# Thirteen tile buffers from the start, a smaller first load, and a bounded number of loads under way

**Profiler page.** How to read it: one execution, slowest core, us unless ns; L and a number is a source line. 1 busy time by engine, 2 the same in 40 slices (tenths; PEclk the granted TensorE clock), 3 DMA queues, 4 the chain that set the end, 5 groups by cost and what they waited for, 6 DMA issues and landing times.

```text
span 703.9 us, 8348 instructions; the slowest of 8 cores (695.1 to 703.9 us)
## 1 busy us (share of the span) xinstructions
PE 660.0 (94%) x3073; PEld 433.9 (62%) x3073; DVE 593.4 (84%) x782; ACT 529.0 (75%) x683; POOL 0.9 (0%) x7
## 2 busy tenths in 40 slices
PE   3899999999999999979999999999999989898983
PEld 2456688669869755545565756666666555455652
DVE  3678953987789999769899989999999887888998
ACT  3689855785677777687897879788888777777883
POOL 0000000000000000000000000000000000000000
PEclk9989999889989898878888988888888988989898
DMA  8999999998599999999999999999999999999970
GB/s 252 339 343 340 344 332 333 343 341 279 159 304 306 341 342 344 345 331 343 344 340 342 333 343 338 340 345 340 338 339 342 342 331 344 339 338 342 337 255 34
DMA packets 31525, 225.35 MB, mean 320 GB/s; under 512 B 3507, under 2 KB 3507, under 8 KB 4539
## 3 DMA queue, kind: packets, MB, share of 16 engines
q1 hardware_dynamic: 31485, 224.83, 94.6%
HBM read 224.29 MB, written 0.52 MB: 319 GB/s over the span
## 4 chain that ended last, share of the span: by engine, by line
PE 56%; DMA 24%; DVE 15%; ACT 3%; issue 1%; SPq 1%; ACTq 0%; DVEq 0%
PE ps L980 53%; DMA raw<-w_all 24%; DVE w_lo L563 10%; DVE ff L769 2%; ACT w_hi L323 2%; SPq L287 1%; PE ps L1006 1%; PE ps L1067 1%; DVE z_stat L792 0%; DVE z L790 0%; PE ps L1034 0%; PE ps L1059 0%; DVE least L623 0%; PE ps L1015 0%; DVE z L889 0%
## 5 line engine op out<-in xcount | busy, mean ns | idle before, releaser
L563 DVE TENSOR_TENSOR w_lo<-raw,w_hi 128x1024 fp32r<-128x1024 f32 x424 | 501.0, 1220 | 74.6 <-ACT w_hi L323 72.8
L323 ACT ACTIVATE w_hi<-raw 128x1024 fp32r<-128x1024 f32 x424 | 437.0, 1057 | 121.9 <-PE ps L980 78.1
L980 PE MATMUL ps<-w_hi,x_hi 128*66 128x512 f32 x352 | 149.6, 425 | 2.8 <-issue 2.0
L980 PE MATMUL ps<-w_hi,x_lo 128*66 128x512 f32 x352 | 148.7, 422 | 0.0
L980 PE MATMUL ps<-w_lo,x_hi 128*66 128x512 f32 x352 | 119.2, 423 | 2.9 <-DVE w_lo L563 2.9
L980 PE MATMUL ps<-w_hi,ext_hi 128*68 128x512 f32 x160 | 68.2, 426 | 12.5 <-ACT w_hi L323 12.5
L980 PEld LDWEIGHTS ps<-w_lo,x_hi 128*66 128x66 f32 x352 | 51.6, 150 | 43.0 <-DVE w_lo L563 9.0
L980 PEld LDWEIGHTS ps<-w_hi,x_hi 128*66 128x66 f32 x352 | 52.7, 150 | 39.1 <-issue 4.6
L980 PEld LDWEIGHTS ps<-w_hi,x_lo 128*66 128x66 f32 x352 | 52.9, 150 | 34.6 <-issue 1.2
L980 PE MATMUL ps<-w_hi,ext_lo 128*68 128x512 f32 x160 | 67.5, 422 | 0.0
L980 PE MATMUL ps<-w_lo,h_t 128*128 128x512 f32 x176 | 60.3, 426 | 5.5 <-DVE w_lo L563 4.9
(11 more groups left out here) (165 smaller groups left out, 550.7 us busy)
## 6 DMA issues: line engine op xcount, KB each, us to landing
raw<-w_all SPq DMA_DIRECT2D x202, 1024.0 KB, 27.7
raw<-x_scores SPq DMA_DIRECT2D x4, 1024.0 KB, 27.4
raw<-x_sums SPq DMA_DIRECT2D x4, 1024.0 KB, 16.6
raw<-w_all SPq DMA_DIRECT2D x4, 512.0 KB, 19.3
consts<-const_in SPq DMA_DIRECT2D x1, 840.0 KB, 13.4
ext_raw<-x_ext_t SPq DMA_DIRECT2D x1, 544.0 KB, 5.7
x_rows<-x_tok SPq DMA_DIRECT2D x1, 528.0 KB
out<-z SPq DMA_DIRECT2D x2, 256.0 KB, 2.0
```

The lines of the kernel that those rows point to most:

```text
L323: act.activation(w_hi[s][:, :], raw[SLOT[n]][:, HW * (i % 2):HW * (i % 2) + HW], ACT.Copy).then_inc(half_hi, 1)
L563: dve.tensor_tensor(w_lo[s][:, :], raw[SLOT[n]][:, HW * (i % 2):HW * (i % 2) + HW], w_hi[s][:, :].bitcast(F32), ALU.subtract).then_inc(hal ...
L980: return pe.matmul(dst, left, right, start=start, stop=stop)
```

**Starting point.**

| what | value |
|---|---|
| time, median of 3 runs | 699.53 us (695.97 to 717.12) |
| span of the profiled execution, slowest core | 703.9 us (cores 695.1 to 703.9) |
| PE busy | 660.0 us, 94% |
| DVE busy | 593.4 us, 84% |
| ACT busy | 529.0 us, 75% |
| DMA | 225.35 MB, mean 320 GB/s |
| granted TensorE clock, median of each die | 0.891 and 0.860 |
| chain that ended last | PE 56%, DMA 24%, DVE 15%, ACT 3% |

**Task.**

```python
proj = x @ w_in                       # 2048 x 7176
splits = b, c, h (1024 each), q, k, v, o (1024 each), gates (8)
y_conv = b * causal_dwconv(c * h, w_sc_conv)
hm = mlstm(q, k, v, gates)            # 4 heads of 256
hm = sigmoid(o) * head_layer_norm(hm, mh_gain)
x = layer_norm(alpha * x + concat(y_conv, hm) @ w_out, ln1_g, ln1_b)
hid = causal_dwconv(x @ w_up, w_ffn_conv) + b_ffn_conv     # 2048 x 11264
val, gate = split(hid)
ff = (silu(gate) * val) @ w_down      # 5632 x 2048
x = layer_norm(alpha * x + ff, ln2_g, ln2_b)
```

**Patch.**

- The tile ring has 13 buffers up to tile 72 and 17 from tile 73. The room comes from the DMA scratch space, which goes from its default to 64 bytes (the arrays began at byte 16512, the buffers begin at 192 now), and from smaller arrays: x rows are loaded straight into `z`, and `z`, `hn`, `hid_tok` and `z2` lie over data that are no longer used.
- The constants lose `ones` and `head_rows`, 0.33 MB, which GpSimd and VectorE now write on the chip. The last scores tile is loaded as half a tile (0.5 MB); its other 64 columns of each block are copied from `ext_raw`.
- x rows are loaded by two DMAs of ScalarE's queue, behind half 13 of the last conv group, and no longer by SyncE.
- The ln2 rows are loaded spread over all partitions (1 MB) behind the last tile, in four parts; before, 32 KB were loaded and spread by four matmuls and four copies of ScalarE ahead of the ffn.
- From tile 100, SyncE waits ahead of tile n for the landing of tile n-4, from tile 150 for that of n-3.

```diff
@@ -89,24 +89,20 @@
-RAW, EARLY, LATE, LAST, SPLIT = 7, 4, 4, 2, 4
-SLOTS = RAW + EARLY + LATE + LAST
-EARLY_TO = (CC // 2 + 1, OUT // 2 + 6, V // 2 - 4, N_TILES)
-LATE_FROM, LAST_FROM = OUT // 2 + 5, OUT // 2 + 12
-FROM = [0] * RAW + [0] * EARLY + [LATE_FROM] * LATE + [LAST_FROM] * LAST
-TO = [N_TILES] * RAW + list(EARLY_TO) + [N_TILES] * (LATE + LAST)
+RAW, LATE, SPLIT = 13, 4, 4
+SLOTS = RAW + LATE
+LATE_FROM = OUT // 2 + 9
 SLOT = []
 for _n in range(N_TILES):
-    _free = [k for k in range(SLOTS) if FROM[k] <= _n < TO[k]]
+    _free = range(RAW if _n < LATE_FROM else SLOTS)
     SLOT.append(min(_free, key=lambda k: (max((m for m in range(_n) if SLOT[m] == k), default=-1), k)))
-EARLY_LAST = [max(m for m in range(EARLY_TO[e]) if SLOT[m] == RAW + e) for e in range(EARLY - 1)]
 USES = [SLOT[1:n + 1].count(SLOT[n]) for n in range(N_TILES)]
 BEFORE = [max((m for m in range(n) if SLOT[m] == SLOT[n]), default=None) for n in range(N_TILES)]
 CONST, CONSTS = {}, 0
-for _name, _rows, _shape in (("ident", P, (P,)), ("order", EXT, (2, EXT)), ("tri", P, (P,)), ("ones", P, (P,)),
-                             ("causal", P, (TOK,)), ("head_rows", HEADS, (HEADS, P)), ("wg", P, (KD, 8)), ("bg", P, (8,)),
+for _name, _rows, _shape in (("ident", P, (P,)), ("order", EXT, (2, EXT)), ("tri", P, (P,)),
+                             ("causal", P, (TOK,)), ("wg", P, (KD, 8)), ("bg", P, (8,)),
                              ("valid", P, (WB,)), ("halo", P, (1,)), ("cw", P, (8, 3)), ("gain", P, (8,)),
                              ("ln1_c", P, (2, KD)), ("fc", P, (2 * NF, 4)), ("eps", P, (2,))):
     CONST[_name] = (_rows, _shape, CONSTS)
@@ -116,15 +112,17 @@
     CONSTS += -(-_size // 8) * 8
-WR = 16512
-RA = WR + (RAW - 2) * TW * 4 + SPLIT * 2 * HW * 4
+LN2_PARTS = ((0, 96), (96, 111), (111, 118), (118, P))
+SCRATCH = 64
+WR = SCRATCH + 128
+RA = WR + 7 * TW * 4 + SPLIT * 2 * HW * 4
 RT = RA + 34816
 RB = RT + 2 * TW * 4
-RC = RB + 32768
+RC = RB + 4 * TW * 4
 SBUF_END = 229368
-def build(nc, x_ext_t, x_tok, x_scores, x_sums, w_all, const_in, ln2_small, out):
+def build(nc, x_ext_t, x_tok, x_scores, x_early, x_sums, w_all, const_in, ln2_rep, out):
     ctx = ExitStack()
     with ctx:
         def at(name, shape, offset, dt=F32):
@@ -133,24 +131,16 @@
         def sem(name):
             return ctx.enter_context(nc.semaphore(name))
-        raw_at = [WR + 8192 * i for i in range(RAW - 2)] + [RT, RT + 8192]
-        raw_at += [RB + 8192 * i for i in range(EARLY)] + [RA + 8192 * i for i in range(LATE)]
-        raw_at += [RC + 8192 + 8192 * i for i in range(LAST)]
+        raw_at = [WR + 8192 * i for i in range(7)] + [RT + 8192 * i for i in range(6)]
+        raw_at += [RA + 8192 * i for i in range(LATE)]
         raw = [at(f"raw{i}", [P, TW], offset) for i, offset in enumerate(raw_at)]
-        w_hi = [at(f"w_hi{i}", [P, HW], WR + 8192 * (RAW - 2) + 8192 * i, F32R) for i in range(SPLIT)]
-        w_lo = [at(f"w_lo{i}", [P, HW], WR + 8192 * (RAW - 2) + 8192 * i + 4096, F32R) for i in range(SPLIT)]
+        w_hi = [at(f"w_hi{i}", [P, HW], WR + 8192 * (7 + i), F32R) for i in range(SPLIT)]
+        w_lo = [at(f"w_lo{i}", [P, HW], WR + 8192 * (7 + i) + 4096, F32R) for i in range(SPLIT)]
         qg_hi = at("qg_hi", [P, KD, HT + 8], RA, F32R)
         qg_lo = at("qg_lo", [P, KD, HT + 8], RA + 17408, F32R)
         u_hi = at("u_hi", [P, KD, HT], RA, F32R)
         u_lo = at("u_lo", [P, KD, HT], RA + 16896, F32R)
-
-        x_rows = at("x_rows", [TOK, D], RB)
-        z = at("z", [TOK, D], RB + 8192)
-        hn = at("hn", [TOK, W_ML], RB + 16384)
-        hid_tok = [[at(f"hid_tok{i}{s}", [TOK, 512], RB + 4096 * i + 2048 * s) for s in range(2)] for i in range(2)]
-        ln2_rows = at("ln2_rows", [P, 2, D // 2], RB + 16384)
-        z2 = at("z2", [P, D // 2], RB + 8192)
         ext_hi = at("ext_hi", [P, KD, EXT], RC, F32R)
         ext_lo = at("ext_lo", [P, KD, EXT], RC + 4352, F32R)
@@ -160,6 +150,10 @@
         ext_raw = at("ext_raw", [P, KD, EXT], RC + 21120)
         probs = at("probs", [P, WB, HT], RC + 21120)
         p_lo = at("p_lo", [P, WB, HT], RC + 8704, F32R)
+        hn = at("hn", [TOK, W_ML], RC + 8704)
+        z = at("z", [TOK, D], RC + 12928)
+        hid_tok = [[at(f"hid_tok{i}{s}", [TOK, 512], RC + 12928 + 4096 * i + 2048 * s) for s in range(2)] for i in range(2)]
+        z2 = at("z2", [P, D // 2], RC + 12928 + 4096)
         h_t = at("h_t", [P, 4 * RING, 2, OWN], RC, F32R)
         c_t = at("c_t", [P, 4, EXT], RC + 25472)
         prod = at("prod", [P, 4, EXT], RC + 26560)
...
@@ -183,11 +177,12 @@
             columns = consts[0:rows, first:first + size]
             return columns.rearrange("p (a b) -> p a b", a=shape[0]) if len(shape) == 2 else columns
-        ident, order, tri, ones, causal, head_rows = (
-            const(n) for n in ("ident", "order", "tri", "ones", "causal", "head_rows"))
+        ident, order, tri, causal = (const(n) for n in ("ident", "order", "tri", "causal"))
         wg, bg, valid_c, halo_c, cw, gain_c, ln1_c, fc, eps = (
             const(n) for n in ("wg", "bg", "valid", "halo", "cw", "gain", "ln1_c", "fc", "eps"))
-        GA = CO + 4 * CONSTS
+        ones = at("ones", [P, P], CO + 4 * CONSTS)
+        head_rows = at("head_rows", [HEADS, HEADS, P], CO + 4 * CONSTS + 512)
+        GA = CO + 4 * CONSTS + 2560
         gate = at("gate", [P, WB, 8], GA)
         f_abs = at("f_abs", [P, WB, HEADS], GA + 128)
         log_f = at("log_f", [P, WB, HEADS], GA + 192)
...
@@ -264,7 +259,7 @@
                 first_s, first_u = S // 2, U // 2
                 if first_s <= n < first_s + 4:
-                    return x_scores[n - first_s]
+                    return x_scores[n - first_s] if n < first_s + 3 else x_early
                 if first_u <= n < first_u + 4:
                     return x_sums[n - first_u]
                 return w_all[n - 4 * (n >= first_s) - 4 * (n >= first_u)]
@@ -272,17 +267,19 @@
             def load(n):
                 if n == LATE_FROM:
                     sp.wait_ge(half_done, CC)
-                if n == LAST_FROM:
-                    sp.wait_ge(half_done, OUT)
-                    sp.wait_ge(conv_turned, 6)
                 if BEFORE[n] is not None:
                     sp.wait_ge(half_lo, 2 * BEFORE[n] + 2)
+                if n >= 100:
+                    landed = n - (4 if n < 150 else 3)
+                    sp.wait_ge(raw_in[SLOT[landed]], 16 * USES[landed])
                 if n in (0, N_TILES - 1):
                     end_in = first_in if n == 0 else last_in
                     for part in range(2):
                         cols = slice(HW * part, HW * part + HW)
                         sp.dma_start(raw[SLOT[n]][:, cols], tile(n)[:, cols]).then_inc(end_in[part], 16)
+                elif n == S // 2 + 3:
+                    sp.dma_start(raw[SLOT[n]][:, 0:HW], tile(n)).then_inc(raw_in[SLOT[n]], 16)
                 else:
                     sp.dma_start(raw[SLOT[n]][:, :], tile(n)).then_inc(raw_in[SLOT[n]], 16)
@@ -290,13 +287,10 @@
             for n in range(N_TILES):
                 if n == 2:
                     sp.dma_start(consts[:, :], const_in).then_inc(consts_in, 16)
-                if n == CC // 2 + 2:
-                    sp.wait_ge(half_lo, 2 * EARLY_LAST[0] + 2)
-                    sp.dma_start(x_rows[:, :], x_tok).then_inc(x_in, 16)
-                if n == OUT // 2 + 9:
-                    sp.wait_ge(y_turned, 2)
-                    sp.dma_start(ln2_in[:, :], ln2_small).then_inc(ln2_in_ready, 16)
                 load(n)
+            sp.wait_ge(half_done, UP_END[PAIRS - 1, 1] + 1)
+            for first, end in LN2_PARTS:
+                sp.dma_start(ln2_rows[first:end, :, :], ln2_rep[first:end, :, :]).then_inc(ln2_in, 16)
             for c in range(2):
                 sp.wait_ge(out_ready, c + 1)
                 sp.dma_start(out[:, 512 * c:512 * c + 512], z2[:, 512 * c:512 * c + 512]).then_inc(stored, 16)
@@ -308,6 +302,7 @@
             pool.memset(turned[:, :, :], 0.0).then_inc(filled, 1)
             pool.memset(least[0][:, :], 0.0).then_inc(filled, 1)
             pool.memset(least[1][:, :], 0.0).then_inc(filled, 1)
+            pool.memset(ones[:, :], 1.0).then_inc(filled, 1)
         @block.scalar
@@ -320,6 +315,12 @@
                     act.wait_ge(raw_in[SLOT[n]], 16 * USES[n])
                 if i >= SPLIT:
                     act.wait_ge(half_done, i - SPLIT + 1)
+                if n == S // 2 + 3:
+                    hi = w_hi[s][:, :].rearrange("p (k t) -> p k t", k=8)
+                    early = raw[SLOT[n]][:, 512 * (i % 2):512 * (i % 2) + 512].rearrange("p (k t) -> p k t", k=8)
+                    act.activation(hi[:, :, 0:OWN], early, ACT.Copy)
+                    act.activation(hi[:, :, OWN:P], ext_raw[:, 8 * (i % 2):8 * (i % 2) + 8, 0:OWN], ACT.Copy).then_inc(half_hi, 1)
+                    return
```

(76 more changed lines are left out.)

**Predicted.** The prediction took compute to bind until 533 us and DMA from there to 681.6 us. From 699.5 us it took 12.3 us (9.3 for buffers, 1 for compute brought forward, 2 for evened engines), giving 687 us, range 680 to 697.

**Effect.** Faster: a run takes 1.7% less time than it did.

The changed kernel takes 687.1 us (median of 4 runs, 685.41 to 688.87), the kernel before 698.4 us beside it. The ratio is 0.983, with a 95% interval from 0.980 to 0.986: 1.7% faster, 11.3 us by the medians. In some executions of any of these kernels the cores of a die show a lower clock and the time is 1.5 to 3% longer; such slow runs are within the medians given here (one of before's four, 717.12 us), while the ratios, and the differences worked out from them, go by the fast runs alone.

The account below looks back on a forecast made before the run.

Parts of the forecast that it names:

- DMA binds the end: Compute engines form the chain until 533 us, DMA from there to 681.6 us, so the last tile's date counts.
- The compute: Ceiling on the gain: from 533 to 681.6 us, 48 tiles leave 15 us, so hardly more can be won.
- The hole is 16.1 us deep, and three tiles, 9.3 us, come back: From 158 to 229 us DMA loses 16.1 us waiting for buffers; loads three tiles further ahead bring back about 9.3 us.
- The saved 0.84 MB are worth 1 us: The 2.5 us of saved loads mostly vanish; shorter constants bring the compute forward by about 1 us.
- the jam: The stretch from 158 to 229 us where SyncE waits for VectorE to release a buffer and DMA falls below 340 GB/s.
- The waits bring 2 us: Evening out the engines may give back some of 4.4 us lost from 669 to 686 us; 2 us counted.
- The wait leaves DMA idle between loads: Strongest way to no gain: 0.1 us idle on each of 112 tiles costs 11 us, giving 698 us; 0.2 gives 710.
- The ln2 rows follow the last tile and land in time: At the end, 1 MB lands about 3 us behind the last tile, still ahead of its use at 699.2 us.

**Why the prediction held in its total and missed in two of its terms.**

The kernel became 1.7% faster (687.1 against 698.4 us) by two causes of like size: thirteen tile buffers closed a hole in the stream of loads at 160 to 230 us, and the waits for landings brought the 16 DMA engines together again, so that the last tile landed earlier. On one chip, where before took 707.4 us and after 696.0 us, the changed kernel with the old narrow ring took 703.8 us (the ring is worth 7.2 us by the ratios), and without the waits 702.9 us (the waits are worth 6.9 us). Each is worth more beside the other: the kernel before with the waits alone took 702.7 us, 4.7 us less, and the changed kernel without them was only 4.5 us faster than before. The forecast was 687 us, from 9.3 us for the ring, 1 us for the bytes and 2 us for the evened engines.

- **DMA binds the end.** Right. The hole that the narrow ring tears, 8.7 us in the mean over the cores, shows as 7.2 us in the time. The compute was no limit: the last half was waited for (1.75 us at 674.18) in the changed kernel.
- **The hole is 16.1 us deep, and three tiles, 9.3 us, come back.** Right in kind, wrong in its size and in how much returns. The 16.1 us came from the slowest core of an execution whose clock was between its two levels (means of 0.83 to 0.98, between 1.2 and 2.4 GHz) in that stretch, and its eight cores lost 10.6 to 17.2 us. In another execution of the same kernel, with the full clock there, they lost 6.6 to 10.2 us. TensorE was busy throughout the hole, so a lower clock would mean later releases of buffers; that this is the whole cause is not shown, for two cores with the same clock lost 16.2 and 11.0 us. Thirteen buffers close such a hole all but altogether (347 and 323 GB/s from 160 to 200 us, where the kernel before had 263 and 299). The term measured 7.2 us, against 9.3.
- **The saved 0.84 MB are worth 1 us.** Not contradicted: put back, they cost 0.4 to 1.0 us by the ratios, with intervals of 0.3%. The reason given for it, that they vanish in the jam, does not fit a kernel with no jam left; whether they bring 1 us or the 2.5 us of their transfer stays open.
- **The waits bring 2 us.** This step failed by its size: 4.7 us on the kernel before, 6.9 us on the changed one. It was read from one slice, in which 4.4 us of DMA went missing. Two things were left out. The drift of the engines lets the last tile land late and leaves work behind it: without the waits the last half had landed at 683.5 us and the span ended 13.4 us later, with them at 679.5 and 11.8 us later (means over the cores), so 4.0 us come from the landing and 1.6 us from the work. And the wider ring lets the engines drift further apart: at the end the first and the last engine lay 15.6 us apart on one load with 17 buffers and no waits, 9.5 us in the kernel before and 2.9 us in the changed one, so that ring and bytes alone won just 4.5 of the 11.3 us.
- **The wait leaves DMA idle between loads** (the way to a slower kernel). It did not, but for one place: with 112 waits of 313 us in all, the share was 0.99 to 1.00 in each 100 us from 300 to 600 us. The price shows where the depth goes from four to three: from 460 to 500 us the cores of the changed kernel loaded 319 GB/s in the mean, against 335 without the waits on the same chip, 1.8 us.
- **The ln2 rows follow the last tile and land in time.** They land in time, for no wait for them shows in the trace. But they do not merely follow. In the kernel before, and in it with the waits added, the two halves of the last tile have landed 2.5 us behind the tile ahead of them; in the changed kernel, which issues the ln2 loads within 1 us behind them, it is 5.2 us (5.4 us in another execution), and 5.3 us with the narrow ring. Without the waits it is 2.6 us in spite of the ln2 loads, so it takes both. Some 2.7 us of the end are therefore likely lost where ln2 loads and evened engines meet; no run took the ln2 loads away, and it is not shown.
- **Not seen:** the x rows, loaded late by ScalarE's queue, now come 3.4 us after VectorE is ready for them. No loss from it shows: all parts of the change other than ring and waits came to about zero together, and compute caught up with DMA at 491 us.

The two misses, 2.1 us too much for the ring and 2.7 to 4.9 us too little for the waits, lie on opposite sides, and the ring and the waits are not independent terms. That the total of 11.3 us came out 1 us from the forecast of 12.3 is in part luck.

How the waits work was told apart by starting them at tile 190 of 212. SyncE then paused for 27.4 us at one load, DMA fell to 0.54 busy while the engines ahead ran dry, and the time was 688.9 us, against 698.1 us of the kernel before on that chip: 9.8 of some 11 us by the ratio. The first and last engine lay 9.6 us apart from 500 to 600 us and 2.3 us at the end. So what counts is that the engines end together. Late engines catch up while those ahead have nothing to do. They may also be faster then: in the last microseconds of the kernel before, at 0.33 busy, the engines moved 137 GB/s, 26 GB/s for each one that ran, and at full share 340 / 16 = 21; in the pause at 0.54 busy it was 23. The Trainium skill's page "DMA: Bandwidth & Descriptors", in its section on why a DMA increments its semaphore by 16, says that the engines of a DMA finish independently and that only the full count means that all data have landed; the 16 increments of one load, up to 15.6 us apart, agree. The Trainium skill's page "HBM Reference", Specifications (TRN2), gives some 358 GB/s for each core when both cores of a pair stream; the 335 to 345 GB/s of the full stretches lie a little below it, which agrees with a limit shared by all engines of a core. Which engines lag, whether they are always the same, and what delays them stays open.

**What to carry to other kernels.**

Where one queue streams large loads through a ring of buffers, look at how the DMA share falls at the end: if it takes over 10 us from 1.0 to 0, as here, the engines may have drifted apart, and the times of the first and the last of a load's 16 increments say by how much. Waiting for the landing of the load three back made them end together here and cost 1.8 us once. A deeper ring closes a hole that a slow stage tears, but lets the engines drift further, so the two belong together. Size a hole over all cores and at more than one granted clock before putting a price on it. Look also at what is issued right behind the last tile: it may share the engines with it.

**What the runs showed that was not expected.**

- Four loads of 1 MB under way, then three, are enough for the full rate: 341 and 340 GB/s from 300 to 400 and from 500 to 600 us, mean over the cores, at 12.5 us to landing, as in the kernel before with 27.7 us (340 in both).
- DMA engines on one ordered queue drift apart: one load's 16 increments lay 2.9 us apart at the start and 15.6 us at the end with 17 buffers and no bound. With at most four loads under way they stayed 5.9 us apart, with three 2.4 us; one pause of 27.4 us, with waits from tile 190, evened them.
- The granted clock of the same kernel differed between executions (0.86 to 0.89 in one, 0.93 to 0.94 in another), with mean spans of 698.3 and 692.7 us over the cores. The hole was 13.3 us deep in the mean in the one and 8.4 us in the other, where the clock in it was 1.00.
- Of two chips the one with the higher clock (0.97 to 0.98 against 0.93 to 0.94) was the slower by 9 us: its loads ran at 336 GB/s and not at 340.
